# Weighted y behind the next w_hi, a late overflow table, another order in w_o, and routing in halves

## What was changed

- w_o: the first half (q = 0) of unit 2 for tile 0 is multiplied before unit 0 for tile 1, the second half after it. Unit 3's high and low parts are made in two halves with semaphores of their own.
- Routing: the last residual and gain of tile 1 go in halves of 512 columns, and the transposes wait by halves; the squares of tile 1 come after both copies of its transposes. The roots of the third norm are worked out on GpSimd. The counting matmuls and those of the slots take fp32r operands; the slot weight is carried as two parts that are summed.
- The overflow table is worked out after the low parts of the next w1 instead of before the first w3; a short comparison stays in the old place.
- At a change of expert, y_weighted comes after the w_hi of one more unit.

```diff
@@ scalar, norm_block and w_o
-                norm(k, 1)
+                if k < 3:
+                    norm(k, 1)
                 transposed_hi(r, 1)
+                if k == 3:
+                    norm(k, 1)
                 hi(Unit(m + 2))
...
-                hi(Unit(U + U_WO + 3))
+                u = Unit(U + U_WO + 3)
...
+                for half in range(2):
+                    part = slice(UNIT // 2 * half, UNIT // 2 * (half + 1))
+                    nc.scalar.activation(w_hi[u.split][:, part], raw[u.raw][:, part], ACT.Copy
+                                         ).then_inc(unit_hi if half else last_half_hi, 1)
@@ scalar, change of expert
                     for u in range(2):
                         hi(moe_unit("w1", j, 0, u))
+                    hi(moe_unit("w3", j, 0, 0))
                     y_weighted(i)
-                    up(j, 0, 2)
+                    up(j, 0, 3)
@@ gpsimd
+            eng.wait_ge(sumsq_ready, 2 * 3 + TT)
+            a, y, w = (m[:, 2 * 3:2 * 3 + TT] for m in (sumsq, rstd, newton))
+            done(eng.tensor_scalar(a, a, RMS_EPS, 0.5, ALU.add, ALU.mult))
+            done(eng.tensor_scalar(y.bitcast(I32), a.bitcast(I32), -0.5, float(0x5F3759DF - (1 << 22)), ALU.mult, ALU.add))
+            for n in range(3):
+                done(eng.tensor_tensor(w, y, a, ALU.mult))
+                done(eng.tensor_tensor(w, w, y, ALU.mult))
+                done(eng.tensor_scalar(w, w, -1.0, 1.5, ALU.mult, ALU.add))
+                if n < 2:
+                    done(eng.tensor_tensor(y, y, w, ALU.mult))
+            eng.tensor_tensor(y, y, w, ALU.mult).then_inc(rstd_ready, 1)
@@ vector, norm_block, w_o and routing
+                if k == 3:
+                    eng.wait_ge(unit_done, m)
+                    eng.wait_ge(gain_landed, 16 * k)
+                    for b in range(2):
+                        part = slice(BANK * b, BANK * (b + 1))
+                        nc.vector.tensor_tensor(x[:, 1, part], x[:, 1, part], ps[:, 2 + b, :], ALU.add).then_inc(x_ready, 1)
+                        eng.wait_ge(x_ready, 4 * (k - 1) + 3 + b)
+                        nc.vector.tensor_tensor(h[:, 1, part], x[:, 1, part], gain[:, part],
+                                                ALU.mult).then_inc(h_ready if b else h_part_ready, 1)
+                    return
...
                 transposed_lo(3 * l + 1, 1)
                 lo(Unit(U + U_WO + 2))
-                lo(Unit(U + U_WO + 3))
+                u = Unit(U + U_WO + 3)
...
+                for half in range(2):
+                    eng.wait_ge(unit_hi if half else last_half_hi, u.n + 1 if half else l + 1)
...
+                transposed_lo(5, 1)
                 chosen_of(0)
-                transposed_lo(5, 1)
-                roots(3)
                 chosen_of(1)
...
+            def overflowing():
+
+                eng.wait_ge(count_done, 1)
+                nc.vector.tensor_scalar(over[:, :], ps[:, COUNT_BANK, 0:E], float(P) + 0.5, None,
+                                        ALU.is_gt).then_inc(over_ready, 1)
...
                     slots(i)
-                    overflow()
+                    overflowing()
                 first_g(i, up(i, 0, prepared))
...
                     lo(moe_unit("w1", i, 1, u))
+                if isinstance(i, int) and i == 0:
+                    overflow()
                 chunk_g(n, i * MOE_CHUNKS + GDENSE, 1, BANK)
@@ tensor, w_o, routing and first expert
-                for t, j in ((0, 0), (0, 1), (1, 0), (0, 2), (1, 1), (0, 3), (1, 2), (1, 3)):
-                    if (t, j) == (1, 0):
+                for t, j, qs in ((0, 0, (0, 1)), (0, 1, (0, 1)), (0, 2, (0,)), (1, 0, (0, 1)), (0, 2, (1,)), (1, 1, (0, 1)),
+                                 (0, 3, (0, 1)), (1, 2, (0, 1)), (1, 3, (0, 1))):
+                    if (t, j, qs) == (0, 2, (0,)):
                         transposes(3 * l + 1, 1, merged_ready, TT * l + 2)
...
-            def down_tile(n, left, k0, t, bank, first, final, halfway=None):
+            def down_tile(n, left, k0, t, bank, first, final, halfway=None, qs=range(2), in_halves=False):
 
                 u = Unit(n)
-                eng.wait_ge(unit_lo, n + 1)
-                for q in range(2):
+                eng.wait_ge(unit_lo, n if in_halves else n + 1)
+                for q in qs:
...
-                        transposes(5, 1, h_ready, 3 * TT + 2)
-
+                        eng.wait_ge(h_part_ready, 1)
+                        transposes(5, 1, h_ready, 3 * TT + 2, in_parts=True)
...
-                count(0, before, 0, True, True)
+                count(0, before_r, 0, True, True)
...
-                count(1, before, 1, False, True)
-                count(COUNT_BANK, ones, 1, False, True).then_inc(count_done, 1)
+                count(1, before_r, 1, False, True).then_inc(places_done, 1)
+                count(COUNT_BANK, ones_r, 1, False, True).then_inc(count_done, 1)
...
-                    last = mm(ps[:, SLOT_BANK, 0:2], sel[:, t, :], cur[:, 2 * TT + 2 * t:2 * TT + 2 * t + 2],
+                    last = mm(ps[:, SLOT_BANK, 0:4], sel[:, t, :], cur_learnt[:, t, :],
...
                 if isinstance(i, int):
-                    eng.wait_ge(items_ready, 1)
+                    eng.wait_ge(over_ready, 1)
                 up_w3(i, 0)
```

More of the change, by code:

```diff
@@ L148, in trunk @@
         before = sb("before", [P])
+        ones_r = sb("ones_r", [P], F32R)
+        before_r = sb("before_r", [P], F32R)
         sumsq = sb("sumsq", [10])
@@ L160, in trunk @@
         logits = sb("logits", [TT, E])
-        pair_gt = sb("pair_gt", [TT, E, E])
-        pair_eq = sb("pair_eq", [TT, E, E])
         rank = sb("rank", [TT, E])
-        chosen = sb("chosen", [TT, E])
+        chosen = sb("chosen", [TT, E], F32R)
         top = sb("top", [TT])
@@ L167, in trunk @@
         total = sb("total", [TT])
-        route = sb("route", [E, 4 * TT])
+        route = sb("route", [E, 2 * TT])
+        learnt = sb("learnt", [E, TT, 4], F32R)
         token_of = sb("token_of", [TT])
@@ L179, in trunk @@
         items = sb("items", [1 + 2 * E], I32)
-        cur = sb("cur", [4 * TT])
+        cur = sb("cur", [2 * TT])
+        cur_learnt = sb("cur_learnt", [TT, 4], F32R)
         cur_weight = sb("cur_weight", [TT])
-        sel = sb("sel", [TT, P])
+        sel = sb("sel", [TT, P], F32R)
         selT = sb("selT", [SEQ], F32R)
         silu = gates
+        pair_gt, pair_eq = (m[:, 0:TT * E * E].rearrange("p (t e j) -> p t e j", t=TT, e=E) for m in (ln_sum, ln_sd))
         pair_sum = ln_rstd
@@ L208, in trunk @@
         half_lo = sem("half_lo")
+        last_half_hi = sem("last_half_hi")
+        last_half_lo = sem("last_half_lo")
         pool_step = sem("pool_step")
@@ L263, in trunk @@
         chosen_ready = sem("chosen_ready")
+        places_done = sem("places_done")
         count_done = sem("count_done")
+        over_ready = sem("over_ready")
+        h_part_ready = sem("h_part_ready")
+        rounded_ready = sem("rounded_ready")
         items_ready = sem("items_ready")
@@ L665, in mixer @@
                 transposed_hi(3 * l + 1, 1)
-                hi(Unit(U + U_WO + 3))
+                u = Unit(U + U_WO + 3)
+                eng.wait_ge(raw_landed[u.raw], u.loads * 16)
+                eng.wait_ge(unit_done, u.n - (SPLIT_SLOTS - 1))
+                for half in range(2):
+                    part = slice(UNIT // 2 * half, UNIT // 2 * (half + 1))
+                    nc.scalar.activation(w_hi[u.split][:, part], raw[u.raw][:, part], ACT.Copy
+                                         ).then_inc(unit_hi if half else last_half_hi, 1)
             def chunk_silu(done_n, g, nt, width):
@@ L1063, in mixer @@
                 lo(Unit(U + U_WO + 2))
-                lo(Unit(U + U_WO + 3))
+                u = Unit(U + U_WO + 3)
+                eng.wait_ge(raw_landed[u.raw], u.loads * 16)
+                for half in range(2):
+                    eng.wait_ge(unit_hi if half else last_half_hi, u.n + 1 if half else l + 1)
+                    part = slice(UNIT // 2 * half, UNIT // 2 * (half + 1))
+                    nc.vector.tensor_tensor(w_lo[u.split][:, part], raw[u.raw][:, part], w_hi[u.split][:, part],
+                                            ALU.subtract).then_inc(unit_lo if half else last_half_lo, 1)
             def chunk_g(done_n, g, nt, width):
@@ L1138, in routing @@
                 eng.wait_ge(chosen_ready, TT)
-                eng.wait_ge(count_done, 1)
+                eng.wait_ge(places_done, 1)
                 done(v.scalar_tensor_tensor(out=place[:, :, :], in0=ps[:, 0:TT, 0:E],
@@ L1156, in slots_of @@
                 v = nc.vector
-                parts = route[:, :, 2 * TT:4 * TT].rearrange("p e (t a) -> p e t a", a=2)
-                done(v.tensor_tensor(parts[:, :, :, 0], token_of[:, :].rearrange("p (a t) -> p a t", a=1).to_broadcast([P, E, TT]),
+                weight = route[:, :, TT:2 * TT]
```

(54 more changed lines are left out.)

## What the kernel has to compute

```python
def token_mixer(h, ...):
    z = h @ w_in
    ...
    merged = jax.nn.sigmoid(g_a) * y_a + jax.nn.sigmoid(g_b) * y_b
    return merged @ w_o

def moe_ffn(h, router, we1, we3, we2):
    logits = (h @ router).astype(jnp.float32)
    top_vals, top_idx = lax.top_k(logits, TOP_K)
    top_w = jax.nn.softmax(top_vals, axis=-1)
    combine = jnp.sum(jax.nn.one_hot(top_idx, N_EXPERTS, dtype=jnp.float32) * top_w[..., None], axis=-2)
    for e in range(N_EXPERTS):
        out = out + combine[..., e:e + 1] * swiglu(h, we1[e], we3[e], we2[e])
    return out
# x = x + token_mixer(rmsnorm(x)); x = x + ffn(rmsnorm(x)), in each layer; a last rmsnorm
```

## Where the time went without the edit

| what | value |
|---|---|
| median of 3 runs | 1496.93 us (1496.74 to 1497.39) |
| the profiled execution | 1497.49 us, span 1495.8 us |
| TensorE matmul busy | 1469.2 us, 98% |
| VectorE busy | 1211.9 us, 81% |
| ScalarE busy | 1010.5 us, 68% |
| GpSimd busy | 179.9 us, 12% |

### Profiler output for the unedited kernel

How to read it: one execution, slowest core, us unless ns; L and a number is a source line. 1 busy time by engine, 2 the same in 40 slices (tenths; PEclk the granted TensorE clock), 3 DMA queues, 4 the chain that set the end, 5 groups by cost and what they waited for, 6 DMA issues and landing times.

```text
span 1495.8 us, 19373 instructions
## 1 busy us (share of the span) xinstructions
PE 1469.2 (98%) x6720; PEld 1210.4 (81%) x6720; DVE 1211.9 (81%) x968; ACT 1010.5 (68%) x831; POOL 179.9 (12%) x180
## 2 busy tenths in 40 slices
PE   8999999999999999999999999999999999999996
PEld 6887888888887778888888888888888888888885
DVE  5898645547898688888888888888888888888886
ACT  5775543444786477777777777777777777777774
POOL 2790000000790100000000000000000000000000
PEclk9999999999999899999999999999999999999999
DMA  9645555546555589999999999999999999999993
GB/s 350 203 169 169 203 191 184 195 153 227 180 187 169 183 319 378 389 360 391 372 354 394 379 359 392 387 361 376 390 371 365 393 382 357 387 385 351 386 368 135
DMA packets 192444, 457.95 MB, mean 306 GB/s; under 512 B 7473, under 2 KB 9569, under 8 KB 192402
## 3 DMA queue, kind: packets, MB, share of 16 engines
q1 hardware_dynamic: 188594, 444.63, 81.9%
q0 software_dynamic: 3808, 12.77, 3.0%
HBM read 449.50 MB, written 7.86 MB: 306 GB/s over the span
## 4 chain that ended last, share of the span: by engine, by line
PE 91%; DVE 4%; ACT 3%; issue 1%; DVEq 0%; DMA 0%; ACTq 0%
PE ps L1328 29%; PE ps L1330 29%; PE ps L1329 29%; PE ps L1540 2%; ACT w_hi L521 2%; DVE w_lo L822 2%; PE ps L1408 1%; PE ps L1633 0%; ACT b_tok L760 0%; PE ps L1417 0%; DVE actT_lo L886 0%; PE ps L1371 0%; DVE h L850 0%; PE ps L1623 0%; ACT actT_hi L537 0%
## 5 line engine op out<-in xcount | busy, mean ns | idle before, releaser
L822 DVE TENSOR_TENSOR w_lo<-raw,w_hi 128x2048 fp32r<-128x2048 f32 x418 | 959.3, 2306 | 226.7 <-ACT w_hi L521 224.4
L521 ACT ACTIVATE w_hi<-raw 128x2048 fp32r<-128x2048 f32 x420 | 804.2, 1917 | 255.0 <-PE ps L1330 255.0
L1328 PE MATMUL ps<-w_hi,actT_hi 128*128 128x512 f32 (+1 forms) x1440 | 566.9, 394 | 6.2 <-DVE actT_lo L886 2.6
L1330 PE MATMUL ps<-w_hi,actT_lo 128*128 128x512 f32 (+1 forms) x1440 | 558.4, 388 | 0.0
L1329 PE MATMUL ps<-w_lo,actT_hi 128*128 128x512 f32 (+1 forms) x1440 | 557.9, 387 | 0.0
L1328 PEld LDWEIGHTS ps<-w_hi,actT_hi 128*128 128x128 f32 x1440 | 270.9, 188 | 64.1 <-DVE w_lo L822 4.9
L1330 PEld LDWEIGHTS ps<-w_hi,actT_lo 128*128 128x128 f32 x1440 | 270.8, 188 | 56.3
L1329 PEld LDWEIGHTS ps<-w_lo,actT_hi 128*128 128x128 f32 x1440 | 271.2, 188 | 52.4
L1328 PE MATMUL ps<-w_hi,branch_hi 128*128 128x512 f32 x600 | 236.2, 394 | 0.6 <-DVE branch_lo L1038 0.6
L1330 PE MATMUL ps<-w_hi,branch_lo 128*128 128x512 f32 x600 | 234.1, 390 | 0.0
L1329 PE MATMUL ps<-w_lo,branch_hi 128*128 128x512 f32 x600 | 233.8, 390 | 0.0
(11 more groups left out here) (178 smaller groups left out, 495.3 us busy)
## 6 DMA issues: line engine op xcount, KB each, us to landing
raw<-in_l_moe_w SPq DMA_DIRECT2D x336, 1024.0 KB, 7.2
raw<-in_l_w_in SPq DMA_DIRECT2D x35, 1024.0 KB, 5.2
raw<-in_l_ffn_w SPq DMA_DIRECT2D x33, 1024.0 KB, 5.1
raw<-in_l_w_o SPq DMA_DIRECT2D x8, 1024.0 KB, 4.9
raw<-in_l_w_b SPq DMA_DIRECT2D x4, 1024.0 KB, 4.8
raw<-in_l_w_a SPq DMA_DIRECT2D x4, 1024.0 KB, 4.9
gain<-in_l_norm POOLq DMA_DIRECT2D x3, 512.0 KB, 4.4
sum_rows<-x POOLq DMA_DIRECT2D x3, 512.0 KB, 6.1
```

The lines of the kernel that those rows point to most:

```text
L521: nc.scalar.activation(w_hi[u.split][:, :], raw[u.raw][:, :], ACT.Copy).then_inc(unit_hi, 1)
L822: nc.vector.tensor_tensor(w_lo[u.split][:, :], raw[u.raw][:, :], w_hi[u.split][:, :], ALU.subtract).then_inc(unit_lo, 1)
L1328: mm(dst, act_hi, wh, start=start, stop=False)
L1330: return mm(dst, act_lo, wh, start=False, stop=stop)
```

## On the chip

| | median | runs |
|---|---|---|
| kernel before | 1497.39 us | 1496.74 to 1497.57, 10 runs |
| kernel after | 1501.68 us | 1500.06 to 1503.11, 10 runs |

What follows compares the result with a forecast made beforehand. TensorE, busy for 98% of the span, was taken to bound the kernel. Terms 5.5 - 2.8 - 2.2 + 0.3 = +0.8 us, plus 0.8 for a lower clock, led to 1498.5 us, range 1494.0 to 1502.5.

Steps and rivals of the forecast that it cites:

- The outcome that was given the largest chance: Whole kernel: a time within 0.2% of before, chance 0.43, against faster 0.22 and slower 0.35.
- w_o, the wait: w_o: TensorE stands until 489.1 instead of 486.4 for unit 2's low part, 2.7 us lost per layer, +5.5 us.
- The way to the other side: w_o: VectorE has unit 2's low part ready in time, w_o gives 2 us back, kernel ends at 1491 us.
- w_o, the clock: w_o: the long idle stretch may bring a lower clock for a few matmuls, 0.8 us added.
- The change of expert: Seven expert changes: y_weighted behind the w_hi delays nothing, removing TensorE starts 0.3 to 0.4 us late, -2.8 us.
- Routing: Routing: gather starts near 515.2 instead of 517.05, waiting for scaled rows; with shorter slots matmuls -2.2 us.
- The overflow table: First expert: the 1.18 us wait goes, but the table delays the next low parts on VectorE, -1.3 and +1.6 us.
- Routing and table together: Routing through first expert: routing's -2.2 us plus the overflow table's -1.3 and +1.6 us.

## Review

### Why the prediction came out as it did

The forecast was 1498.5 us, within a range of 1494.0 to 1502.5; measured were 1501.68 us, slower by 0.28%. The outcome that was given the largest chance, within 0.2%, did not come. The main cause of the slowdown is the new order in w_o: with the old order put back on TensorE alone the kernel took 1492.39 us, 9.3 us less.

- **w_o, the wait: forecast +2.7 us a layer, right.** The prediction read from VectorE's order that the low part of w_o's third unit (unit 2) comes only behind the low part of the transposed activations, so that the half of this unit that was put into TensorE's 0.98 us wait behind the transposes can't run there and holds up everything behind it. The wait rose from 0.98 to 3.86 us in each layer, 2.9 us more. With the wait filled with matmuls of no use, which takes the clock out of it, each w_o still took 2.7 to 2.8 us more than before. The way to the other side that the prediction named, the low part ready in time and 1491 us, was run: with the two VectorE operations exchanged the wait was 0.74 us and the kernel took 1491.46 us. That it came so close to 1491 is partly luck: w_o gave back 0.8 us and not 2, the changes of expert gave more than forecast, and the 1491 keep the 0.8 us that were added for a lower clock, though no matmul of w_o ran at the lower rate there.
- **w_o, the clock: forecast 0.8 us in all, about 4 measured. This is the term that was mis-sized most.** After the wait the matmuls started 0.43 us apart instead of 0.227: the granted clock was at 0.56 and 0.58 in the two 4 us windows of layer 1 behind it, the mark of its lower level (1.2 of 2.4 GHz). It fell behind a stretch in which TensorE had little to do but wait 3.86 us, and rose again while it worked on matmuls at the lower rate. Some 8 matmuls ran so in layer 0 and 13 in layer 1, at 0.2 us more each: 1.6 + 2.6 = 4.2 us. With 16 matmuls of no use put into the wait the clock stayed at 1.00 and the kernel took 1497.78 us, 3.9 us less, though the useful matmuls started no earlier. The Trainium skill (TensorE: Matmul & The Clock Gate, section "What's actually happening") says that "the default state is throttled, and activity releases the throttle"; the run with the filled wait agrees.
- **The change of expert: forecast -2.8 us, measured -3.9 in the trace and -3.7 in time, by a run of the old kernel with this part alone (1493.35 us).** The mechanism held, and the low part comes in time. The size was too small: the first matmul started 0.44 us late and not 0.3 to 0.4 (768.55 to 769.22 at the second change, where 0.23 would do), and the forecast did not count that the matmul behind a wait also needs longer until the next one starts, 0.34 us (649.38 to 649.72 at the first change, 769.22 to 769.55 at the second) instead of 0.23. Together that is 0.56 us a change.
- **Routing: forecast -2.2 us, measured -1.0 between the profiled executions before and after.** As forecast, the gather now waits for the scaled rows behind GpSimd's 14 operations; they took 0.28 us each from start to start (3.85 us in all) instead of the estimated 0.25. Sel came 3.1 us earlier instead of 2.5, which did not count. The gather starts 1.3 us earlier, not 1.85, and its 32 matmuls then took 5.99 us instead of 5.45. This length went with the granted clock and not with the routing: 5.45 us at 0.67 before, 5.99 at 0.60 after, and 6.71 at 0.53 in the run of the old kernel with the change of expert alone, whose routing is the old one.
- **The overflow table: forecast -1.3 and +1.6 us, measured -1.18 and +1.43 as waits, +0.5 over the whole first expert.** The work left one place on VectorE without slack for another.
- **Routing and table together: forecast -1.9 us, and at most 0.5 came of it.** This step failed. From routing to the second expert the old kernel took 141.62 us, and 141.56 with the change of expert alone. With the changed routing and table it was 141.10 us in the kernel after, but 141.59 to 141.74 in the three other runs that have them (old order in w_o, low part first, wait filled). The gather came less early than forecast, and in these four traces it ran at a granted clock of 0.54 to 0.60. The old kernel hides a longer gather: with the gather 1.3 us longer, the wait for the table behind it shrank from 1.18 to 0.17 us. The new one does not: from the end of the gather to the second expert it took 121.5 to 121.6 us in all four traces, with a wait for the low parts of 1.41 to 1.43 us in each.
- **Not forecast: about 1.0 us more** from the second expert on, for which the shorter slots matmuls (0.13 us each, six times) are the likely cause of some 0.8. They were not run alone.

So the forecast lay 3.2 us low, 0.5 of it in the time before (it counts from 1496.9, the comparison had 1497.39), and it lay no lower because its errors went both ways: in w_o it was 3.5 us short (6.3 forecast with the clock, 9.8 measured), for routing and table 1.4 us too hopeful, and in the expert loop 2.1 us too cautious. That these partly cancelled is luck. The sum of the terms as measured, 9.8 - 1.0 + 0.5 - 4.9, is +4.4 us.

### What to carry to other kernels

When work is moved into a hole of one engine, look up in the other engines' programs when each of its operands is made, and move that as well: here an exchange of two VectorE lines turns 1501.68 us into 1491.46. In this kernel a TensorE wait of 3.86 us had to be costed twice, as itself and by the matmuls that then ran at the lower clock: 2.9 us and 1.6 to 2.7 us a layer. Behind its waits of 0.98 and 1.43 us the matmuls came 0.23 us apart again. Before an earlier start is counted as a gain, ask which wait behind it ends last: a gather that was 1.3 us longer cost the old kernel nothing, as a wait behind it took the time up. On a kernel whose TensorE is 98% busy, waits of 0.3 us that come back at every step are worth more than they show, 0.56 us each here.

### What the runs showed of the hardware

The number of matmuls at the lower clock is not the same behind waits of equal length: about 8 after 3.86 us in layer 0 and 13 after 3.86 us in layer 1 of one execution. The Trainium skill (TensorE: Matmul & The Clock Gate, section "What's actually happening") says of a kernel's start that the number of slow matmuls varies from run to run; the two layers of this execution differ in the same way.

The times of the kernel after also spread more, over 3.0 us in ten runs (1500.06 to 1503.11), than those of before (0.8 us in ten runs). That the slow matmuls in w_o make this spread is not shown: with the wait filled and the clock at 1.00 there, ten runs still spread over 2.0 us (1496.88 to 1498.85). The kernel with the change of expert alone, which keeps the old routing, spread over 0.8 us in nine runs. That the gather's clock makes the spread, since the new routing no longer hides it, is likely and was not tested.

The gather shows how much the clock differs between executions in the same place: its 32 matmuls of the old routing took 5.45 us at a granted clock of 0.67 in one execution and 6.71 us at 0.53 in another.

A dependent operation of two numbers a row took 0.20 us on GpSimd and 0.28 us from start to start, on VectorE 0.16 and 0.19 to 0.20 us (510.63 to 510.83 in the kernel before). The same roots took 3.85 us in 14 operations on GpSimd and 2.3 us in 12 on VectorE.
